# Replicating the silu rows of a modulation by a DRAM round trip instead of TensorE products with diagonals

## The chip, the cores and the metric

The kernel runs on one core of a Trainium2 chip. The metric is device time in microseconds for one execution of the whole program; lower is better. The time before is the median of three runs, 1604.51 us (1602.8 to 1605.22). Everything below is read from one profiled execution.

## The reference, cut to what matters

A two-layer diffusion backbone works on 512 latent tokens and 256 context tokens with 1024 channels. Each layer scales and shifts its inputs by a modulation, which comes from one conditioning vector for the latent tokens (`c`) and one for the context tokens (`c_ctx`):

```python
silu_c, silu_cc = jax.nn.silu(c), jax.nn.silu(c_ctx)
for layer in range(DEPTH):
    mod = jnp.split((silu_c @ w_ada[layer] + b_ada[layer])[:, None, :], 6, axis=-1)
    mod_c = jnp.split(silu_cc @ w_ada[layer] + b_ada[layer], 6, axis=-1)
    a_lat = modulate(rms_norm(h, g[0]), mod[0], mod[1])
    a_ctx = modulate(rms_norm(hc, g[0]), mod_c[0], mod_c[1])
    ...   # projections and attention, gated residual, squared-ReLU MLP
```

The change concerns only how `silu_c` and `silu_cc`, 1024 numbers each, are brought into a form that VectorE can use.

## The kernel before, in words

**Two forms of silu.** `silu` is a tile of 128 partitions by 8 by 2: channel 128 k + p of vector s stands in partition p at [k, s]. TensorE uses this form directly for the first eight units of the modulation weights (`modulation_rows`, L1899). All the other units of the modulation (12 early ones in the first layer's input projection, the rest later) are computed on VectorE as a dot product along the free dimension: each partition holds a transposed weight row of 1024 channels and multiplies it by `silu_rows`, in which every partition holds the whole of silu (128 partitions by 2 by 1024, L3368 and L3382). So `silu_rows` has to be a copy of the 1024 numbers in every one of 128 partitions.

**How `silu_rows` is made before.** VectorE multiplies the identity (from `kons`, the loaded constants) by columns of silu into four blocks of four diagonals (`silu_diag`, L4056, 128 by 512 each). TensorE multiplies a matrix of ones by each block (`spread`, L1887), which puts the row into every partition of a PSUM bank, and VectorE copies the four banks to `silu_rows` (`spread_rows`, L4080).

**The opening.** SyncE's queue (SPq) issues all loads in a written order: columns and constants, the latent rows `h` (two loads of 1 MB), then first_raw 0, the first weight unit (raw, L1064), first_raw 1 and 2, the context rows, first_raw 3, 4, 5, the second weight unit, first_raw 6 and 7, the small tables (L1283, L1284). first_raw j, 1 MB, is the modulation weight for channel block j. Issue 7 waits for `modulation_rows(0)`. The queue then waits for all eight `modulation_rows` before it goes on with the further weights (L1286).

TensorE's order is written out in `opening` (its part is printed below): spread 0 and 1, `modulation_rows(0)`, spread 2, `modulation_columns(0)`, spread 3, `modulation_rows(1)`, and from j = 2 a loop of `modulation_rows(j)` (waits for first_raw j and for the count of finished modulation blocks to reach j - 1), `turn_first(j, 0)` (four transposes of normalised rows), `first_unit(j - 2, 0)` (the first weight unit's products for channel block j - 2, four token tiles in three passes) and `modulation_columns(j)`. Then come the last blocks and the same for the context tokens (s = 1).

ScalarE computes exp for silu, the squares of the latent rows (`first_square`, L2217), normalises one tile, splits the first weight unit (`split_hi`, L2186), and then in each step copies the modulation row (L2847), copies and rounds activations (`first_group`, L2329, L2859). VectorE makes silu, the diagonals, the roots of the norms, the copies of the spread rows, the modulation values (`first_mods`, L4087, L4088), the low part of the weights (`split_lo`, L2967) and of the activations (`first_lo`, L4106). After its part of `opening` it does two small sums, waits for `silu_rows` and starts `input_projection`, whose first work is the products L3368 with `silu_rows`; behind them in its order stands the low part of weight unit 2 (L2967), which TensorE needs when it comes to that unit. The first products' weights come from SPq (L1064) into the two `raw` slots.

Of the kernel before, what the change touches and what calls it, by code (L numbers as in the profile page):

```python
# [15 lines left out]
F32 = mybir.dt.float32  # L16
# [3 lines left out]
ALU = mybir.AluOpType  # L20
# [3 lines left out]
P = 128  # L24
D = 1024
KT = D // P
# [61 lines left out]
def build(nc, x, ctx, cols, rows, consts, tables, na_bias, w_ada, w_ada_t, w_ff1, w_ff2, w_in_even,  # L88
# [32 lines left out]
    with ExitStack() as stack:  # L121
# [3 lines left out]
        def place(name, shape, dt, offset=None):  # L125
            size = int(np.prod(shape[1:])) * (2 if dt == BF16 else 4)
            if offset is None:
                offset = at[0]
                at[0] += (size + 31) // 32 * 32
            return nc.alloc_sbuf_tensor_at(name, shape, dt, offset=offset)  # L130
# [66 lines left out]
        silu_diag = place("silu_diag", [P, 4, 4, P], F32, C + 24 * KB)  # L197
# [46 lines left out]
        token_rows = nc.dram_tensor("token_rows", (FF_CHUNKS, 7, P, 2, HALF), F32, kind="Internal").ap()  # L244
        h_rows = nc.dram_tensor("h_rows", (P, NT, D), F32, kind="Internal").ap()
# [139 lines left out]
        s_sdg = sem("silu_diagonal_ready")  # L385
        s_spread = sem("silu_spread")
        s_srow = sem("silu_rows_copied")
# [926 lines left out]
        def _(pe):  # L1314
# [569 lines left out]
            def spread(i):  # L1884

                pe.wait_ge(s_sdg, i + 1)
                pe.matmul(bank(i), ones, silu_diag[:, i, :, :].rearrange("p a b -> p (a b)"),  # L1887
                          start=True, stop=True).then_inc(s_spread, 1)

# [31 lines left out]
            def first_unit(k, s):  # L1921

                pe.wait_ge(s_lo, W_IN0 + 1)
                if k == 0:
                    pe.wait_ge(s_srow, 4) if s == 0 else pe.wait_ge(s_mods0, KT)
                wait_split_activations("pre00", k, s)
                for t in tiles(s):
                    a = slice(P * t, P * t + P)
                    last = three_pass(bank(product_bank(G_IN0 + t), UW), (ahi[:, k, a], alo[:, k, a]),
                                      (whi[0][:, k, :], wlo[0][:, k, :]), k == 0, k == KT - 1)  # L1930
                    if k == KT - 1:
                        last.then_inc(s_g, 1)

            def opening():

                spread(0)
                spread(1)
                modulation_rows(0)
                spread(2)
                modulation_columns(0)  # L1940
                spread(3)
# [234 lines left out]
        def _(act):  # L2176
# [666 lines left out]
            act.activation(sexp[:, :], colv[:, C_C:C_C + 2 * KT], ACT.Exp, scale=-1.0).then_inc(s_ac, 1)  # L2843
            def modulation_rows(j):

                act.wait_ge(s_adap, j + 1)
                act.activation(modrow[j % 2][:, :], bank(7 - j % 2, UW), ACT.Copy).then_inc(s_modrow, 1)  # L2847
# [13 lines left out]
            def opening():  # L2861
# [14 lines left out]
                first_group(KT - 1, 0)  # L2876
                for k in range(KT):
                    first_group(k, 1)
# [70 lines left out]
        def _(dve):  # L2949
# [1103 lines left out]
            dve.wait_ge(s_kons, 16)  # L4053
            for i in range(4):
                col = silu[:, 4 * (i % 2):4 * (i % 2) + 4, i // 2]
                dve.tensor_tensor(silu_diag[:, i, :, :], ident.unsqueeze(1).broadcast_to([P, 4, P]),  # L4056
                                  col.unsqueeze(2).broadcast_to([P, 4, P]), ALU.mult).then_inc(s_sdg, 1)
# [18 lines left out]

            def spread_rows(i):

                dve.wait_ge(s_spread, i + 1)
                dve.tensor_copy(silu_rows[:, i // 2, 512 * (i % 2):512 * (i % 2) + 512], bank(i)).then_inc(s_srow, 1)  # L4080
# [28 lines left out]
            def opening():  # L4109
# [3 lines left out]
                spread_rows(0)  # L4113
                spread_rows(1)
                spread_rows(2)
                first_mods(0)
                spread_rows(3)
# [21 lines left out]
            dve.wait_ge(s_srow, 4)  # L4139
# [116 lines left out]
```

## Time and profile before

| what | before |
|---|---|
| median of three runs | 1604.51 us (1602.8 to 1605.22) |
| profiled execution, its own time | 1604.59 us |
| span of the profiled execution | 1602.8 us |
| TensorE busy | 1560.3 us (97%) |
| VectorE busy | 1282.7 us (80%) |
| ScalarE busy | 846.0 us (53%) |
| DMA, mean over the span | 138 GB/s |
| DMA in the first fortieth (40 us) | 359 GB/s, 16 engines at 8 tenths |

The profiled execution's time (1604.59 us) is the span (1602.8 us) and 1.8 us around it, and agrees with the median. The span is cut into stretches below; times "at" a point are microseconds from its start. A weight load row (PEld) runs beside the product rows (PE). "x4" merges four instructions, and the time is then from the first's start to the last's end. The DMA share is that of the core's 16 DMA engines.

### The profile page before, as it was taken

Reading aid. Unit: us, or ns where it says so; the run is one execution under the profiler, and the core shown is the slowest. Engines: PE = TensorE matmul, PEld = TensorE weight load, DVE = VectorE, ACT = ScalarE, POOL = GpSimd, SP = SyncE. Lnnn points to the kernel's source line nnn. Section 1 sums busy time; section 2 is a strip of 40 time slices with the busy share of each in tenths; the row PEclk is TensorE's granted clock in tenths of the full one; section 3 lists DMA queues with packets and bytes.
Section 4 is the critical chain, followed back from the end, with each engine's and each line's share of the span. In section 5 each row is a group of like instructions: output and inputs, shape, how many; then the busy total and the mean of one; then the engine's idle time right before and its main releaser. Section 6 shows DMA issues by size and latency. Waiting matters only on the chain. (4 is left out here: it accounts for less than half of the span.)

```text
span 1602.8 us, 24946 instructions
## 1 busy us (share of the span) xinstructions
PE 1560.3 (97%) x9392; PEld 1351.1 (84%) x9392; DVE 1282.7 (80%) x2047; ACT 846.0 (53%) x1515; POOL 156.8 (10%) x171
## 2 busy tenths in 40 slices
PE   7999999999999999999999999999999899999997
PEld 4999888878779999998888778988878778888886
DVE  5889777776789888889989688876784688787778
ACT  5443366766476455565444566226674655554452
POOL 1000176332000000000000000003340000000000
PEclk9999999999999999999999999999999999999999
DMA  8533522002506556688853313443023132222221
GB/s 359 191 132 110 164 52 59 11 19 112 223 27 224 188 187 221 217 283 322 310 190 99 122 59 139 171 158 106 28 80 110 66 115 105 106 105 106 105 80 53
DMA packets 55990, 220.95 MB, mean 138 GB/s; under 512 B 6208, under 2 KB 19392, under 8 KB 41024
## 3 DMA queue, kind: packets, MB, share of 16 engines
q1 hardware_dynamic: 55872, 219.37, 39.1%
q8 instruction: 75, 1.23, 0.3%
q14 instruction: 43, 0.35, 0.1%
HBM read 181.33 MB, written 27.26 MB: 130 GB/s over the span
## 5 line engine op out<-in xcount | busy, mean ns | idle before, releaser
L1471 PE MATMUL ps<-whi,ahi 128*128 128x256 f32 (+1 forms) x496 | 149.0, 300 | 2.0 <-DVE alo L4106 1.6
L1473 PE MATMUL ps<-whi,alo 128*128 128x256 f32 (+1 forms) x496 | 147.1, 297 | 0.0
L1472 PE MATMUL ps<-wlo,ahi 128*128 128x256 f32 (+1 forms) x496 | 147.1, 296 | 0.0
L1473 PE MATMUL ps<-ahi,wlo 128*128 128x512 f32 (+2 forms) x368 | 138.6, 377 | 0.0
L1838 PE MATMUL ps<-whi,tok_hi 128*128 128x512 f32 x336 | 131.7, 392 | 0.2 <-DVE tok_lo L3709 0.2
L1838 PE MATMUL ps<-whi,tok_lo 128*128 128x512 f32 x336 | 130.8, 389 | 0.0
L1838 PE MATMUL ps<-wlo,tok_hi 128*128 128x512 f32 x336 | 130.7, 389 | 0.0
L1471 PE MATMUL ps<-ahi,whi 128*128 128x512 f32 (+1 forms) x336 | 128.4, 382 | 2.4 <-DVE wlo L2967 1.9
L1472 PE MATMUL ps<-alo,whi 128*128 128x512 f32 (+1 forms) x336 | 127.9, 381 | 0.0
L2678 ACT ACTIVATE whi<-down_land 128x1024 fp32r<-128x1024 f32 x56 | 59.3, 1059 | 103.2 <-PE ps L1838 89.9
L3382 DVE SCALAR_TENSOR_TENSOR ada_junk<-mod_raw,silu_rows 128x1024 bf16<-128x1024 f32 x80 | 97.7, 1222 | 11.0 <-DMA mod_raw<-in_w_ada_t 8.0
L1471 PEld LDWEIGHTS ps<-whi,ahi 128*128 128x128 f32 x496 | 94.7, 191 | 5.4 <-issue 2.9
L3465 DVE TENSOR_REDUCE nmax<-ps 128x1 f32<-128x768 f32 (+1 forms) x96 | 74.4, 776 | 29.4 <-PE ps L1523 28.6
L1472 PEld LDWEIGHTS ps<-wlo,ahi 128*128 128x128 f32 x496 | 94.8, 191 | 2.4
L1473 PEld LDWEIGHTS ps<-whi,alo 128*128 128x128 f32 x496 | 94.8, 191 | 2.5
L3705 DVE TENSOR_TENSOR wlo<-down_land,whi 128x1024 fp32r<-128x1024 f32 x56 | 68.5, 1223 | 28.9 <-ACT whi L2678 28.7
L1473 PEld LDWEIGHTS ps<-ahi,wlo 128*128 128x128 f32 x368 | 69.5, 189 | 11.5
L1838 PEld LDWEIGHTS ps<-whi,tok_hi 128*128 128x128 f32 x336 | 63.1, 188 | 14.4 <-issue 1.4
L1814 PE MATMUL ps<-t_hi,whi 128*128 128x384 f32 x224 | 74.9, 334 | 0.2 <-ACT snap L2657 0.2
L1471 PEld LDWEIGHTS ps<-ahi,whi 128*128 128x128 f32 x336 | 63.4, 189 | 13.6 <-DVE wlo L2967 2.4
L1814 PE MATMUL ps<-t_hi,wlo 128*128 128x384 f32 x224 | 74.8, 334 | 0.0
L1814 PE MATMUL ps<-t_lo,whi 128*128 128x384 f32 x224 | 74.8, 334 | 0.0
(362 smaller groups left out, 4339.7 us busy)
## 6 DMA issues: line engine op xcount, KB each, us to landing
raw<-in_w_ff SPq DMA_DIRECT2D x48, 1024.0 KB, 4.8
tok_in<-token_rows SPq DMA_DIRECT2D x56, 384.0 KB, 3.5
mod_raw<-in_w_ada_t SPq DMA_DIRECT2D x16, 1024.0 KB, 6.0
down_land<-in_w_ff SPq DMA_DIRECT2D x32, 512.0 KB, 5.7
token_rows<-hs SPq DMA_DIRECT2D x40, 384.0 KB, 3.5
raw<-in_w_ada_t SPq DMA_DIRECT2D x12, 1024.0 KB, 4.8
mod_raw<-in_w_ada_t SPq DMA_DIRECT2D x24, 512.0 KB, 5.8
raw<-in_w_in_odd SPq DMA_DIRECT2D x9, 1024.0 KB, 5.1
```

Of the source, the lines that this page charges most:

```text
L1471: pe.matmul(dst, lhs[0], rhs[0], start=first, stop=False)
L1472: pe.matmul(dst, lhs[0], rhs[1], start=False, stop=False)
L1473: return pe.matmul(dst, lhs[1], rhs[0], start=False, stop=last)
L1814: last = pe.matmul(dst, w_[:, k, a], x_[:, k, :], start=opens and k == 0 and i == 0, stop=k == 3 and i == 2, skip_group_check=name in ("p6 ...
L1838: ins = pe.matmul(dst, x_[m % 4][:, k, a], w_[:, k, :], start=first and not chained and k == 0 and j == 0, stop=last and k == 1 and j == 2 ...
L2678: act.activation(down_slot(m)[0], down_source(name, c), ACT.Copy).then_inc(s_dhi, 1)
L3382: dve.scalar_tensor_tensor(out=ada_junk[:, :], in0=weights, scalar=1.0, in1=silu_rows[:, s, :], op0=ALU.mult, op1=ALU.mult, accum_out=mods ...
L3465: dve.tensor_reduce(nmax[:, s % 4:s % 4 + 1], ps[:, 1024 * (s % 2):1024 * (s % 2) + width], AX.X, ALU.max, negate=True).then_inc(s_mx, 1)
L3705: dve.tensor_tensor(lo, down_source(name, c), hi.bitcast(F32), ALU.subtract).then_inc(s_dlo, 1)
```

## The change

The four diagonal products, their TensorE products, their PSUM copies and the three semaphores around them go. ScalarE, right after its exp, waits for `silu` and issues a transfer of the tile to a DRAM tensor `silu_stream` laid out k, s, p: neighbouring channels lie in neighbouring partitions, so each element of 4 bytes goes to DRAM by itself (the two k, s neighbours of one partition are 512 bytes apart there), 2048 of them. Later, in ScalarE's part of `opening`, between `first_group(7, 0)` and `first_group(0, 1)`, `silu_back` waits for that transfer and issues two transfers, one for each s, each of which reads the eight rows of 128 channels (512 bytes each) once for every partition: 512 KB each, 1 MB in all. VectorE's wait before `input_projection` is now for all three transfers (a count of 48). TensorE no longer waits for `silu_rows` before its first product.

```diff
--- before.py
+++ after.py
@@ -194,7 +194,6 @@
         G = at[0]
         gate = place("gate", [P, 2, D], F32)
         silu_rows = place("silu_rows", [P, 2, D], F32, G)
-        silu_diag = place("silu_diag", [P, 4, 4, P], F32, C + 24 * KB)
         gate_first = place("gate_first", [P, 2, D], F32, A + 28 * KB)
         S2 = at[0]
         at[0] += 12 * KB
@@ -242,6 +241,7 @@
         in_hi0 = place("in_hi0", [P, KT, UW], F32R, C + 40 * KB)
         in_lo0 = place("in_lo0", [P, KT, UW], F32R, C + 8 * KB)
         token_rows = nc.dram_tensor("token_rows", (FF_CHUNKS, 7, P, 2, HALF), F32, kind="Internal").ap()
+        silu_stream = nc.dram_tensor("silu_stream", (KT, 2, P), F32, kind="Internal").ap()
         h_rows = nc.dram_tensor("h_rows", (P, NT, D), F32, kind="Internal").ap()
 
         token_hi = [ahi[:, 2 * j:2 * j + 2, SEQ:TOK] for j in range(4)]
@@ -382,9 +382,7 @@
         s_mod = sem("mods_ready")
         s_mods0 = sem("first_mods_ready")
         s_silu = sem("silu_ready")
-        s_sdg = sem("silu_diagonal_ready")
-        s_spread = sem("silu_spread")
-        s_srow = sem("silu_rows_copied")
+        s_srow = sem("silu_rows_moved")
         s_ada = sem("modulation_unit_done")
         s_block = sem("block_product_done")
         s_part_hi = sem("up_block_hi_done")
@@ -1881,12 +1879,6 @@
             pe.wait_ge(s_kons, 16)
             pe.wait_ge(s_silu, 2)
 
-            def spread(i):
-
-                pe.wait_ge(s_sdg, i + 1)
-                pe.matmul(bank(i), ones, silu_diag[:, i, :, :].rearrange("p a b -> p (a b)"),
-                          start=True, stop=True).then_inc(s_spread, 1)
-
             def modulation_rows(j):
 
                 r = raw_of_ada[j]
@@ -1921,8 +1913,8 @@
             def first_unit(k, s):
 
                 pe.wait_ge(s_lo, W_IN0 + 1)
-                if k == 0:
-                    pe.wait_ge(s_srow, 4) if s == 0 else pe.wait_ge(s_mods0, KT)
+                if (k, s) == (0, 1):
+                    pe.wait_ge(s_mods0, KT)
                 wait_split_activations("pre00", k, s)
                 for t in tiles(s):
                     a = slice(P * t, P * t + P)
@@ -1933,12 +1925,8 @@
 
             def opening():
 
-                spread(0)
-                spread(1)
                 modulation_rows(0)
-                spread(2)
                 modulation_columns(0)
-                spread(3)
                 modulation_rows(1)
                 turn_first(0, 0)
                 modulation_columns(1)
@@ -2841,6 +2829,17 @@
 
             act.wait_ge(s_small, 16)
             act.activation(sexp[:, :], colv[:, C_C:C_C + 2 * KT], ACT.Exp, scale=-1.0).then_inc(s_ac, 1)
+            act.wait_ge(s_silu, 1)
+            act.dma_start(silu_stream.rearrange("k s p -> p (k s)"), silu[:, :, :].rearrange("p k s -> p (k s)"),
+                          allow_slow_non_contiguous=True).then_inc(s_srow, 16)
+
+            def silu_back():
+
+                act.wait_ge(s_srow, 16)
+                for s in range(2):
+                    act.dma_start(silu_rows[:, s, :].rearrange("p (k n) -> p k n", n=P),
+                                  silu_stream[:, s, :].partition_broadcast(P)).then_inc(s_srow, 16)
+
             def modulation_rows(j):
 
                 act.wait_ge(s_adap, j + 1)
@@ -2874,6 +2873,7 @@
                         split_hi_part(W_IN0 + 1, 2 * j - 10)
                         split_hi_part(W_IN0 + 1, 2 * j - 9)
                 first_group(KT - 1, 0)
+                silu_back()
                 for k in range(KT):
                     first_group(k, 1)
 
@@ -4050,11 +4050,6 @@
                               ALU.mult).then_inc(s_silu, 1)
             dve.wait_ge(s_silu, 1)
             dve.tensor_copy(silu32[:, :, 0:2], silu[:, :, :]).then_inc(s_silu, 1)
-            dve.wait_ge(s_kons, 16)
-            for i in range(4):
-                col = silu[:, 4 * (i % 2):4 * (i % 2) + 4, i // 2]
-                dve.tensor_tensor(silu_diag[:, i, :, :], ident.unsqueeze(1).broadcast_to([P, 4, P]),
-                                  col.unsqueeze(2).broadcast_to([P, 4, P]), ALU.mult).then_inc(s_sdg, 1)
             gains = colv[:, C_G:C_G + 64]
             link(dve.tensor_scalar(gains, gains, RSTD_GAIN, None, ALU.mult))
             link(dve.tensor_scalar(subc[:, :], colv[:, C_SUB:C_SUB + 1], 1.0 - LAM_INIT, None, ALU.mult))
@@ -4073,11 +4068,6 @@
                 dve.wait_ge(s_ac, 2)
                 link(dve.tensor_tensor(neglam[:, :], lamt[:, 1:2], lamt[:, 0:1], ALU.subtract))
                 link(dve.tensor_scalar(neglam[:, :], neglam[:, :], -LAM_INIT, None, ALU.add))
-
-            def spread_rows(i):
-
-                dve.wait_ge(s_spread, i + 1)
-                dve.tensor_copy(silu_rows[:, i // 2, 512 * (i % 2):512 * (i % 2) + 512], bank(i)).then_inc(s_srow, 1)
 
             def first_mods(j):
 
@@ -4110,11 +4100,7 @@
 
                 pre_root("pre00", 0)
                 pre_root("pre00", 2)
-                spread_rows(0)
-                spread_rows(1)
-                spread_rows(2)
                 first_mods(0)
-                spread_rows(3)
                 split_lo(W_IN0)
                 for j in range(1, KT):
                     if j == KT - 1:
@@ -4136,7 +4122,7 @@
 
             opening()
             lambda_sums()
-            dve.wait_ge(s_srow, 4)
+            dve.wait_ge(s_srow, 48)
             input_projection(0, W_IN0)
 
             for t in range(NTL - 1):
```

## Rows read from the trace of the kernel before

**Rows 1.** The page, busy time and share of each engine.

```profile
PE 1560.3 (97%) x9392; PEld 1351.1 (84%) x9392; DVE 1282.7 (80%) x2047; ACT 846.0 (53%) x1515; POOL 156.8 (10%) x171
```

**Rows 2.** Windows: length, busy us of PE, PEld, DVE, ACT, POOL; clock; DMA share; GB/s.

```profile
3.60:35.60 32.00, 27.09 (x200) 16.58 (x200) 18.20 (x48) 18.02 (x30) 3.34 (x3) 1.00 1.02 419
35.60:55.00 19.40, 17.66 (x156) 15.60 (x157) 14.48 (x37) 10.58 (x27) 2.61 (x2) 1.00 0.56 211
```

**Rows 3.** Timeline, 0 to 20 us: start, length, engine, line, operation, [idle before <-releaser].

```profile
3.62 0.18 DVE L4049 TENSOR_TENSOR silu<-colv,sexp 128x16 f32<-128x16 f32 x1
...
3.92 2.49 DVE L4056 TENSOR_TENSOR silu_diag<-kons,silu 128x512 f32<-128x512 f32 x4
...
4.75 3.75 PE L1887 MATMUL ps<-silu_diag,kons 128*128 128x512 f32 x4 [4.75 <-DVE silu_diag L4056]
...
6.75 1.06 ACT L2217 ACTIVATE junk<-h 128x1024 bf16<-128x1024 f32 x1 [3.77 <-DMA h<-in_x]
...
15.40 1.90 ACT L2186 ACTIVATE whi<-raw 128x2048 fp32r<-128x2048 f32 x1
...
16.43 2.05 PE L1887 MATMUL ps<-silu_diag,kons 128*128 128x512 f32 x2
...
18.41 1.66 PE L1899 MATMUL ps<-first_raw,silu 128*32 128x256 f32 x16
...
18.52 0.69 DVE L4080 COPY silu_rows<-ps 128x512 f32<-128x512 f32 x1 [1.49 <-PE ps L1887]
...
19.13 2.28 DVE L2967 TENSOR_TENSOR wlo<-raw,whi 128x2048 fp32r<-128x2048 f32 x1
```

**Rows 4.** L1274, the issues of first_raw 6 and 7, one each, with time to landing.

```profile
L1274 SPq DMA_DIRECT2D first_raw<-in_w_ada x1: 2107/2107/2107, 9.4 to 9.4; - x1
...
DMA to landing us min/median/max: 26.2/26.2/26.2
...
L1274 SPq DMA_DIRECT2D first_raw<-in_w_ada x1: 328/328/328, 13.8 to 13.8; - x1
...
DMA to landing us min/median/max: 24.3/24.3/24.3
```

**Rows 5.** Timeline, 32 to 40 us, modulation rows on PE and the values before.

```profile
32.03 0.23 DVE L4088 TENSOR_SCALAR scl<-mods,colv 128x2 f32<-128x2 f32 x1
...
35.76 1.07 PE L1899 MATMUL ps<-first_raw,silu 128*32 128x256 f32 x16 [0.60 <-DVE scl L4088]
...
39.12 1.07 PE L1899 MATMUL ps<-first_raw,silu 128*32 128x256 f32 x16
```

**Rows 6.** DMA: windows 5:35, 45.9:47.5, 1087:1102 (two lines) and 38.5:40 (queue: packets, MB, share).

```profile
DMA packets 2047, 12.65 MB, mean 422 GB/s; under 512 B 191, under 2 KB 191, under 8 KB 816
...
DMA packets 84, 0.69 MB, mean 430 GB/s; under 512 B 0, under 2 KB 0, under 8 KB 0
...
DMA packets 1832, 1.52 MB, mean 101 GB/s; under 512 B 363, under 2 KB 1831, under 8 KB 1831
...
q1 hardware_dynamic: 1831, 1.50, 41.7%
...
q1 hardware_dynamic: 17, 0.01, 2.0%
```

**Rows 7.** Timeline, 44 to 48 us, where ScalarE turns to the context tokens.

```profile
44.45 0.55 ACT L2329 ACTIVATE tmp<-ps,mods,scl 128x256 f32<-128x256 f32 x1
...
46.24 0.42 DVE L4106 TENSOR_TENSOR alo<-tmp,ahi 128x256 fp32r<-128x256 f32 x1
...
47.06 0.36 PE L1471 MATMUL ps<-whi,ahi 128*128 128x256 f32 x1
```

**Rows 8.** Timeline, 54 to 75 us, first use of silu_rows to weight unit 2.

```profile
54.93 1.22 DVE L3368 SCALAR_TENSOR_TENSOR ada_junk<-raw,silu_rows 128x1024 bf16<-128x1024 f32 x1
...
68.26 2.29 DVE L2967 TENSOR_TENSOR wlo<-raw,whi 128x2048 fp32r<-128x2048 f32 x1
...
74.67 0.36 PE L1471 MATMUL ps<-whi,ahi 128*128 128x256 f32 x1
```

## The prediction

> **What bounds the kernel now.** I read the page first: TensorE is busy 97% of the span [rows 1], and nothing in the diff touches the work behind the opening, so the change can only move the time at which the opening hands over. Next I cut the opening into windows. In the first, from 3.6 to 35.6 us, the DMA engines are full (share 1.02, 419 GB/s) while TensorE's products are busy 27.1 of 32.0 us; in the second the DMA share is 0.56 [rows 2]. So I asked which load TensorE meets just as it lands. Load 6 of first_raw is issued at 9.4 and lands 26.2 us later, at 35.6; load 7 lands at 13.8 + 24.3 = 38.1 [rows 4]. TensorE's products on load 6 start at 35.76 after an idle time of 0.60 us [rows 5]. The trace names a VectorE scl as releaser, but the code waits there for five modulation blocks, and the fifth was finished with the scl that starts at 32.03 [rows 5]; what came last is the load. The products on load 7 start at 39.12 [rows 5], one microsecond after it lands, because TensorE's own loop takes 3.36 us a step. **So up to 35.6 us the stream of loads sets the pace, and from there TensorE's loop does.** Whatever is saved before 35.6 us is worth nothing unless load 6 comes sooner, and whatever delays load 6 is paid in full.
>
> **What is removed.** (a) Four VectorE products with the identity, 2.49 us together, from 3.92 on [rows 3]. VectorE has nothing else then, since the squares on ScalarE begin at 6.75, after the first latent rows have landed [rows 3]: worth 0. (b) Spread 0 and 1 on TensorE, 3.75 us from 4.75 [rows 3], while TensorE has nothing to work on: 0. (c) Spread 2 and 3. The last takes 2.05 us from 16.43, and only then do the products on load 1 start, at 18.41 [rows 3]; they can start up to 2 us sooner. (d) The four copies out of PSUM. The last, at 18.52, stands in front of the low part of the first weight unit, which starts at 19.13 [rows 3], while its high part was ready at 15.40 + 1.90 = 17.30: up to 1.8 us sooner. (c) and (d) run in parallel, so together they move the start of the loop by nearly 2 us, not 4. But at 35.6 us the loop waits for load 6 again and the 2 us become idle time: 0 at the end. If the cover of load 6 were gone, about 1.9 us would be the gain.
>
> **What is added on the way out.** The transfer of silu to DRAM is 2048 elements of 4 bytes, 128 for each DMA engine, issued at about 4 us, right behind the silu that ends at 3.80 [rows 3]. It comes on ScalarE's queue, so it stands beside the load stream and not behind it, and the 16 engines have no spare time until load 6 is in [rows 2]. If an engine takes turns between the two queues, one packet each, then the 2047 - 191 = 1856 load packets of the window from 5 to 35 us [rows 6], 116 for each engine, let about 116 of the 128 elements through before load 6 lands. What one costs no row shows; the nearest are these. The only 4-byte packets of this trace are the completion writes of the loads, 191 in the window from 5 to 35 us, which moved 12.65 MB; at the 430 GB/s of a window without them that would take 29.42 us [rows 6]. The other 0.58 us, times 16 engines, over 191 packets, is 49 ns each, an upper value for them since 4 KB packets take part of it. A packet of 1 KB or of a completion in the band moves takes 0.417 x 15 x 16 / 1831 = 55 ns on average, and a packet of 576 bytes in the tail of the tables 0.020 x 1.5 x 16 / 17 = 28 ns [rows 6]. I take 40 ns, between the last and the first, since both are of the same small kind: 116 x 0.040 = **4.6 us** later for load 6. Ends: nothing, if small packets fit into the gaps of the big ones; and 110 ns, twice the band moves' packet, if a 4-byte write into DRAM costs a read besides: 116 x 0.110 = 12.8 us.
>
> The Trainium skill, "DMA: Bandwidth & Descriptors", section "Measured (HBM→SBUF, 128 partitions, SWDGE, issued from GpSimd)", puts a small packet at about 10.5 ns; an estimate from that page would be 128 x 0.0105 = 1.3 us, so a time of about 1606. The same page, in "Specifications", says that under 512 bytes the engine does a read-modify-write, which speaks against the change and for the upper end; no row here shows such a write.
>
> The issue itself stands on ScalarE between the exp and the first square at 6.75 [rows 3], about 2.8 us of room. An issue on SPq with nothing in its way took 0.33 us, one behind a full queue 2.1 us [rows 4]. Both are hidden: 0. Behind it on ScalarE wait the squares, the roots and so all normalised rows, which matters in a rival.
>
> **What is added on the way back.** ScalarE waits for the outward transfer (by then about 44.5 us and later than the whole load stream, so it has landed) and issues two transfers before the copy at 44.45 [rows 7]. Two issues of 0.33 to 0.5 us make that copy up to 1.0 us late. Its rounding ends 1.0 us after its start, at 45.45, and VectorE takes the result only at 46.24, TensorE at 47.06 [rows 7]: 0.8 us of cover on VectorE, and the other 0.2 us fall into the time before 47.06. I take 0; without the cover, 1.0. The two transfers are 2048 packets of 512 bytes, 128 for each engine; at no more than the 55 ns of rows 6 that is 7.0 us of every engine, beside 19.4 us of which the loads fill 0.56 [rows 2]. Issued at about 45.5, they land by about 53 to 57.5. VectorE wants them at 54.93 [rows 8], so it may wait up to 2.6 us. Behind that wait stand the products with silu_rows and the low part of weight unit 2 (68.26 to 70.55), which TensorE takes up at 74.67 [rows 8]: 4.1 us of cover, so 0. A shift of the opening moves all of these alike.
>
> **The sum.** 0 for all that is removed, +4.6 for the outward transfer, 0 for the return: 1604.6 of the profiled execution + 4.6 = 1609.2. The profiled execution is the median of the runs within 0.1 us, so I predict 1609.1.
>
> **The rivals.**
> 1. *Small packets are nearly free* (the one that ends on the other side: not slower). Place: the DMA engines before load 6; it decides if an element costs under 28 ns, since 116 x 28 = 3.2 us. For it: the 28 ns of the 576-byte packets, most of which is their bytes; the engine's bytes, not its packets, fill the stream. Against it: 49 and 55 ns [rows 6]. Time: 1604.6 to 1607.8; where load 6 is not delayed at all the 2 us saved still end in the wait for it, 1604.6, or at best 1602.7. The Trainium skill's 10.5 ns would put the time in here. 0.36.
> 2. *A 4-byte write into DRAM is dear*, 60 to 110 ns and more: +7 to +13 us, 1611.6 to 1617.4. Nothing in the trace shows a small write into DRAM, so only the far bound speaks. 0.11.
> 3. *ScalarE is held by its own issue.* SPq's queue shows that an issue can be held (2.1 us, rows 4), and this one brings 128 elements for each engine at once. If half of them must be taken first, at one for each load packet (30 us / 116 = 0.26 us, and 0.04 of its own), the issue lasts 64 x 0.30 = 19 us, the first square starts at 23 instead of 6.75, and with some 5 us of room ahead of the first transposes the opening ends 11 us later: about 1616. Against it: the queue of SPq took more than ten loads before it was held. 0.06.
> 4. *The return is late*: VectorE waits more than 4.1 us beyond 54.93 and TensorE waits for weight unit 2. It would have to land after 59, 14 us after its issue; two loads of 1 MB lie beside it. 1611 with the outward cost. 0.03.
> 5. *A real gain*, over 3.2 us: load 6 would have to be no bound, and both spread products and copies would have to count. Rows 4 and 5 exclude nearly all of it. 0.03.
> The forecast itself, an element at 28 to 60 ns, +3.2 to +7 us, has 0.41.
>
> **The numbers.** A measurement of this kernel tells about 0.2%, 3.2 us, from no change. Slower by more: 0.41 + 0.11 + 0.06 + 0.03 = 0.61; within: 0.36; faster by more: 0.03. The range from 1603.5 to 1616 holds the forecast, nearly all of rivals 1 and 4 and part of 2 and 3. Cases of both kinds hold much of the chance: the forecast's own range is 1607.8 to 1611.6.
>
> **What would show it.** In the changed profile: over 2000 more packets under 512 bytes before 40 us, and load 6 landing near 40 instead of 35.6, with an idle TensorE of several microseconds just before its products; loads 0 to 5 late by a growing amount; the first square still at 6.75 (else rival 3); the products on load 1 near 16.6; VectorE's first product with silu_rows by 62 us, and TensorE starting weight unit 2 without a wait; then the same work at a constant shift to the end. I am wrong if load 6 lands within 3 us of 35.6, if ScalarE is idle until far beyond 6.75, or if the shift arises after 40 us.

## The result, and the profile after

The changed kernel takes 1606.82 us (median of 18 runs, 1605.71 to 1608.8) and the kernel before 1604.62 (18 runs, 1602.8 to 1605.76): a ratio of 1.0015, 95% interval [1.0009, 1.0022], so 2.2 to 2.4 us slower. That lies clear of zero, but under the 0.2% that the prediction called the limit, on the side to which it had given 0.36. The forecast was 1609.1: its direction is there, and so is the transfer that it named as the cause, but its size is about double.

The profiled execution took 1607.81 us with a span of 1606.0, which is 3.2 more than before. Of these, 2.0 arise in the opening, as shown below; at 700 us the same work is still 2.01 us late (702.59 against 700.58), and the rest comes later, in one execution each, and is no more than executions of one kernel differ. First the page (busy time by engine; packets; the new queue).

```profile
PE 1555.5 (97%) x9384; PEld 1350.2 (84%) x9384; DVE 1276.0 (79%) x2039; ACT 846.0 (53%) x1515; POOL 157.7 (10%) x171
...
DMA packets 60134, 222.01 MB, mean 138 GB/s; under 512 B 8304, under 2 KB 23536, under 8 KB 45168
...
q10 hardware_dynamic: 4144, 1.06, 0.3%
```

Against [rows 1], 4.8 us of TensorE's busy time are gone and so are 6.7 us of VectorE's. The kernel is slower all the same, which is the first thing to learn from it: busy time that is removed and time that is gained are two things. The windows that [rows 2] had:

```profile
3.60:35.60 32.00, 19.85 (x177) 14.00 (x178) 11.60 (x37) 15.58 (x27) 3.34 (x3) 1.00 1.03 389
35.60:55.00 19.40, 17.99 (x162) 16.03 (x161) 12.74 (x33) 11.71 (x24) 3.54 (x2) 1.00 0.82 300
```

In the first the DMA engines are as full as before (1.03), yet they move 389 GB/s where they moved 419. This is the loss: 30 GB/s over 32 us are 0.96 MB, or 2.3 us at the old rate. Here is where the loss shows, first in the issue views of load 6 and of the outward transfer (duration in ns, start, then the time to landing), then in the timeline (start, length, engine, line, operation).

```profile
L1272 SPq DMA_DIRECT2D first_raw<-in_w_ada x1: 2327/2327/2327, 10.0 to 10.0; - x1
...
DMA to landing us min/median/max: 27.6/27.6/27.6
```

```profile
L2833 ACTq DMA_DIRECT2D silu_stream<-silu x1: 418/418/418, 3.8 to 3.8; - x1
...
DMA to landing us min/median/max: 37.1/37.1/37.1
```

```profile
3.78 0.42 ACTq L2833 DMA_DIRECT2D silu_stream<-silu  x1
...
7.28 1.06 ACT L2205 ACTIVATE junk<-h 128x1024 bf16<-128x1024 f32 x1 [4.35 <-DMA h<-in_x]
...
18.60 1.94 PE L1891 MATMUL ps<-first_raw,silu 128*32 128x256 f32 x16 [1.30 <-DMA first_raw<-in_w_ada]
...
34.09 1.07 PE L1891 MATMUL ps<-first_raw,silu 128*32 128x256 f32 x16
...
37.78 1.07 PE L1891 MATMUL ps<-first_raw,silu 128*32 128x256 f32 x16 [0.27 <-DMA first_raw<-in_w_ada]
...
41.15 1.07 PE L1891 MATMUL ps<-first_raw,silu 128*32 128x256 f32 x16
...
45.95 1.00 ACTq L2840 DMA_DIRECT2D silu_rows<-silu_stream  x2
47.08 0.57 ACT L2317 ACTIVATE tmp<-ps,mods,scl 128x256 f32<-128x256 f32 x1 [0.50 <-PE ps L1910]
...
49.09 0.36 PE L1469 MATMUL ps<-whi,ahi 128*128 128x256 f32 x1
...
56.96 1.22 DVE L3368 SCALAR_TENSOR_TENSOR ada_junk<-raw,silu_rows 128x1024 bf16<-128x1024 f32 x1
...
66.90 1.92 ACT L2174 ACTIVATE whi<-raw 128x2048 fp32r<-128x2048 f32 x1 [7.00 <-DMA raw<-in_w_in_even]
...
76.69 0.36 PE L1469 MATMUL ps<-whi,ahi 128*128 128x256 f32 x1
```

Load 6 lands at 10.0 + 27.6 = 37.6 instead of 35.6 [rows 4], its products start at 37.78 instead of 35.76 [rows 5], the next at 41.15 instead of 39.12, the context tokens' products at 49.09 instead of 47.06 [rows 7], VectorE's first product with silu_rows at 56.96 instead of 54.93, TensorE's second weight unit at 76.69 instead of 74.67 [rows 8]. From 36 us to this point everything is 2.02 or 2.03 us late, and nothing is added there. The outward transfer, 8 KB, is on its way for 37.1 us and lands at 40.9, later than load 6.

Load 6 is not the only load that is late, nor the first. The issue views of loads 0 and 3, first before (L1274), then changed (L1272):

```profile
L1274 SPq DMA_DIRECT2D first_raw<-in_w_ada x1: 467/467/467, 2.6 to 2.6; - x1
DMA to landing us min/median/max: 9.1/9.1/9.1
...
L1274 SPq DMA_DIRECT2D first_raw<-in_w_ada x1: 468/468/468, 5.5 to 5.5; - x1
DMA to landing us min/median/max: 18.8/18.8/18.8
...
L1272 SPq DMA_DIRECT2D first_raw<-in_w_ada x1: 467/467/467, 2.6 to 2.6; - x1
DMA to landing us min/median/max: 11.0/11.0/11.0
...
L1272 SPq DMA_DIRECT2D first_raw<-in_w_ada x1: 525/525/525, 5.7 to 5.7; - x1
DMA to landing us min/median/max: 21.5/21.5/21.5
```

| load | 0 | 1 | 2 | 3 | 4 | 5 | 6 | 7 |
|---|---|---|---|---|---|---|---|---|
| lands before | 11.7 | 16.7 | 19.2 | 24.3 | 26.8 | 30.7 | 35.6 | 38.1 |
| lands changed | 13.6 | 18.5 | 21.7 | 27.2 | 29.8 | 32.5 | 37.6 | 40.1 |
| later by | 1.9 | 1.8 | 2.5 | 2.9 | 3.0 | 1.8 | 2.0 | 2.0 |

The delay does not grow load by load: nearly all of it is there when load 0 lands. TensorE's loop is late with the loads. Its products on load 5 start at 34.09 instead of 31.73, and it stands only 0.27 us for load 6, where it stood 0.60 before [rows 5]. So two chains end within 0.27 us of each other here, load 6 and a loop that the earlier loads, and slower groups of products behind them (explained below), had already made late; with load 6 alone in time, TensorE would have come to it at 37.51, still 1.75 us late (an estimate from these rows).

The queues of the window from 24 to 28 us tell how (packets, MB, share of the 16 engines' time):

```profile
q1 hardware_dynamic: 203, 1.51, 98.3%
q10 hardware_dynamic: 203, 0.00, 2.9%
```

One element for one packet of the loads, exactly the turn-taking that was assumed; other windows of 4 us between 12 and 36 us have, loads first, 202/202, 249/249, 294/294, 226/227 and 232/231. By its own records an element costs 0.029 x 4 x 16 / 203 = 9 ns. Over 5 to 35 us it is 11 ns (0.038 x 30 x 16 / 1641).

### The profile page after: what moved, and what is told of

Read it like the earlier page. It is cut to its first block and busy times, and to the rows that moved or that the text cites. A ratio compares the mean times of both kernels' runs of the same rounds, so it can differ in the third digit from the quotient of the medians.

```text
span 1606.0 us, 24925 instructions
## 1 busy us (share of the span) xinstructions
PE 1555.5 (97%) x9384; PEld 1350.2 (84%) x9384; DVE 1276.0 (79%) x2039; ACT 846.0 (53%) x1515; POOL 157.7 (10%) x171
## 3 DMA queue, kind: packets, MB, share of 16 engines
q1 hardware_dynamic: 55872, 219.37, 39.1%
## 5 line engine op out<-in xcount | busy, mean ns | idle before, releaser
L1469 PEld LDWEIGHTS ps<-ahi,whi 128*128 128x128 f32 x336 | 63.5, 189 | 13.5 <-DVE wlo L2967 2.3
```

The lines of the kernel that those rows point to most:

```text
L1469: pe.matmul(dst, lhs[0], rhs[0], start=first, stop=False)
```

## The experiments

Times are medians against that of the kernel before, measured beside them; ratios come with 95% intervals. Landing times and rows are from one execution of each kernel. Diffs with line names of the changed kernel unless one says that it is made on the kernel before.

**1. The same transfer in 128 runs of 64 bytes.**

```
-  act.dma_start(silu_stream.rearrange("k s p -> p (k s)"), ...)
+  act.dma_start(silu_stream.rearrange("k s p -> (k s p)").rearrange("(p e) -> p e", p=P), ...)
```

> The changed kernel with the outward transfer laid out partition by partition, so that it is 128 runs of 64 bytes (8 for each DMA engine) instead of 2048 of 4 bytes; the return is unchanged, so silu_rows holds the channels in another order and the modulation of the later units is wrong. Theory A (the 4-byte elements delay the load stream): load 6 of first_raw lands near 35.7 instead of 37.6, the shift at the first product with silu_rows falls from +2.0 to about 0, and the time is 1604.6 (ratio to before 1.000). Rival B (the outward issue on ScalarE, the return or the removed TensorE work cost the 2 us): the time stays at 1606.8 (1.0014).

1605.51 against 1604.82, 1.0003 [0.9994, 1.0012]. The kernel leaves the channels in another order and is otherwise the changed one. Load 6 lands at 9.6 + 26.0 = 35.6 and its products start at 35.72: cutting the same 8 KB into elements was the whole delay of the loads. But a new wait shows, in the timeline:

```profile
56.38 1.23 DVE L3368 SCALAR_TENSOR_TENSOR ada_junk<-raw,silu_rows 128x1024 bf16<-128x1024 f32 x1 [1.18 <-DMA silu_rows<-silu_stream]
...
66.75 1.91 ACT L2174 ACTIVATE whi<-raw 128x2048 fp32r<-128x2048 f32 x1 [8.71 <-DMA raw<-in_w_in_even]
...
69.16 0.39 PE L1469 MATMUL ps<-whi,ahi 128*128 128x256 f32 x1 [1.14 <-ACT stage L2405]
...
76.24 0.36 PE L1469 MATMUL ps<-whi,ahi 128*128 128x256 f32 x1
```

VectorE waits 1.18 us for the return. These products release the weight buffer into which the next load goes; its issue starts at 61.45 (before at 59.98), that load lands about 2 us late (ScalarE's high part starts at 66.75, before at 64.65), the copies queued behind it on ScalarE are late, and TensorE waits 1.14 us for a bank and begins weight unit 2 1.57 us later than before (76.24 against 74.67). The prediction gave this wait 4.1 us of cover, counted on the low part of weight unit 2; the tighter path goes over the buffer's release. In the changed kernel that path was just missed: the return landed at 57.0, when VectorE came to it.

**2. The elements late**, behind the copy of modulation row 7, when the loads of the opening are in.

```
   modulation_rows(j)
+  if j == KT - 1:
+      silu_out()      # the outward transfer, moved here
   first_group(j - 1, 0)
```

> The changed kernel with the outward transfer, unchanged in form, issued on ScalarE behind its copy of modulation row 7 (about 40.5 us), when the load stream has ended. Theory A: load 6 lands near 35.6, nothing is late before 44 us; the outward transfer lands 3 to 5 us after its issue, so ScalarE's wait in front of the return costs 0 to 2 us, and the return lands before 57: time 1604.6 to 1606 (1.000 to 1.001). Rival C (the elements cost by themselves wherever they stand): 1606.8. Rival D (the removed products are worth up to 2 us once nothing delays the loads): 1602.7 (0.9988).

1620.73, 1.0100 [1.0086, 1.0114]: none of the theories had this. Up to 44 us nothing is late. Then, in the timeline, the issue of the return, and the first work behind it:

```profile
58.41 1.00 ACTq L2843 DMA_DIRECT2D silu_rows<-silu_stream  x2
59.53 0.56 ACT L2317 ACTIVATE tmp<-ps,mods,scl 128x256 f32<-128x256 f32 x1 [14.75 <-issue]
```

The elements, issued at 40.2, needed 18.2 us, and ScalarE stood waiting for them before it could issue the return. Beside them went fewer loads than in the opening. The queues from 40 to 58.4 us:

```profile
q1 hardware_dynamic: 704, 3.41, 81.1%
q10 hardware_dynamic: 2064, 0.01, 9.3%
```

That is 13 ns of engine time for an element by its own record (0.093 x 18.4 x 16 / 2064), so the records do not hold the 18.2 us. 935 elements were done by 46 us, 195 from 46 to 52, and 934 from 52 to 58: in the middle both queues nearly stood. A window of 2 us (columns as above, the last is GB/s) and its queues:

```profile
46.00:48.00 2.00, 1.31 (x12) 1.11 (x10) 0.56 (x2) 0.00 (x0) 0.00 (x0) 1.00 1.02 41
```

```profile
q1 hardware_dynamic: 19, 0.08, 86.2%
q10 hardware_dynamic: 24, 0.00, 16.1%
```

19 load packets and 24 elements in 32 us of engine time, 41 GB/s, where the kernel before moved 414 in the same two microseconds: the DMA share says "full" and little moves. The cost of such elements is not a price apiece. Why both queues stood is open.

**3. Kernel before, with the outward transfer added** and read by nobody.

```
+ act.wait_ge(s_silu, 1)
+ act.dma_start(silu_stream.rearrange("k s p -> p (k s)"), silu ...).then_inc(s_strm, 16)
```

> The kernel before, with its diagonals and products, and only the outward transfer of 2048 elements added; nobody reads it. Theory A with no worth in what is removed: the same +2.0 to +2.3 as the whole change, 1606.7 (1.0013). If the removed work had hidden a part of the cost, more: up to +4, 1608.6 (1.0025). Rival B (the return costs): 1604.6.

1608.37, 1.0021 [1.0012, 1.0030], +3.5 us: the transfer alone makes a loss, and no smaller one than the whole change.

```profile
L1276 SPq DMA_DIRECT2D first_raw<-in_w_ada x1: 2854/2854/2854, 9.8 to 9.8; - x1
DMA to landing us min/median/max: 28.0/28.0/28.0
```

Load 6 lands at 9.8 + 28.0 = 37.8, 2.2 us late. The remaining microsecond is TensorE's: it stands for load 3, and its granted clock falls.

```profile
27.19 1.30 PE L1902 MATMUL ps<-first_raw,silu 128*32 128x256 f32 x16 [1.67 <-DMA first_raw<-in_w_ada]
```

```profile
25.00:30.00 5.00, 3.33 (x30) 2.51 (x29) 0.97 (x3) 1.44 (x3) 0.00 (x0) 0.79 1.01 415
```

A part of that window was granted 1.2 GHz, and the products on load 6 start at 38.79, a microsecond after it landed. So the loop, and not the load, was last there.

**4. A second outward transfer** behind the first.

```
+ act.dma_start(silu_stream2.rearrange("k s p -> p (k s)"), silu ...).then_inc(s_strm, 16)
```

> The changed kernel with a second outward transfer like the first, to a DRAM tensor that nobody reads, issued right behind it. Theory A with turns (each DMA engine takes one element for each packet of the load stream, so the first transfer already takes all turns until the stream ends): load 6 still lands near 37.6, the second transfer's elements run after about 40 us, and the time stays within 1 us of the changed kernel, 1606.8 to 1607.8 (1.0014 to 1.0020). Rival E (elements are taken as they come, and each costs): load 6 lands near 39.6, time 1608.8 (1.0026).

1618.12, 1.0087 [1.0073, 1.0101], +13.5 us. Load 6 landed at 39.1, near rival E's 39.6 and not at theory A's 37.6, but that is no part of the 13.5: TensorE came to load 6 only at 49.53, without a wait (before at 35.76, 13.8 us sooner). The loss is the issue:

```profile
4.23 17.12 ACTq L2838 DMA_DIRECT2D silu_stream<-silu  x1
21.39 1.06 ACT L2207 ACTIVATE junk<-h 128x1024 bf16<-128x1024 f32 x1 [18.48 <-issue]
```

The first issue took 0.42 us, the second held ScalarE for 17.12, and the first square started at 21.39. Rival 3 of the prediction exists, one transfer further on; it had put 19 us, a square at 23 and a time of about 1616.

**5. 1024 elements of 8 bytes.**

```
+  act.dma_start(silu_stream.rearrange("k s p -> (k s p)").rearrange("(k p s) -> p k s", p=P, s=2), ...)
```

> The changed kernel with the outward transfer laid out k, p, s: 1024 elements of 8 bytes, 64 turns for each DMA engine, instead of 2048 of 4 bytes (the return then brings the channels in another order, so the modulation of the later units is computed with a wrong order). Theory A2 (one element for each load packet, and each turn delays the load stream by about 19 ns whatever its size): the outward transfer ends after 64 load packets of each engine, near 23 us, and load 6 lands at 35.6 + 64 x 0.019 = 36.8; time 1605.7 to 1606.0 (ratio 1.0007). Rival F (the cost goes by bytes or is fixed for the transfer): load 6 at 37.6, time 1606.8 (1.0014).

1607.47, 1.0015 [1.0006, 1.0024] (this kernel too leaves the channels in another order). The transfer took 22.0 us and landed at 25.8, so half the turns, as expected (though near 23 was expected for it); load 6 landed at 9.5 + 28.1 = 37.6, as late as with all of them. **Not proportional to the number**: the same 2.0 us are now 31 ns for each of 64 turns. Nor does the cost go by the bytes or come with every transfer, since experiment 1 sends the same 8 KB without any. Where the time goes is seen in the DMA view of 2 to 42 us, GB/s in 40 slices of 1 us, first the kernel before, then the changed one, then this one.

```profile
GB/s 221 172 385 418 410 434 430 459 401 442 426 418 410 426 426 426 385 401 422 438 426 434 410 418 426 434 401 401 426 434 426 418 426 386 353 151 20 16 0 77
```

```profile
GB/s 225 88 385 381 422 410 431 418 352 434 402 320 410 377 385 402 426 398 344 394 348 311 320 336 410 443 402 418 418 393 443 402 418 418 402 447 313 249 57 1
```

```profile
GB/s 225 156 406 393 422 414 447 418 410 418 410 303 222 418 394 435 443 353 419 410 369 107 336 377 426 442 434 401 426 451 401 401 434 451 418 401 351 189 27 16
```

In the last one, the slices from 13 to 15 us (303, 222) and from 22 to 25 (369, 107, 336) lack 0.30 + 0.46 = 0.76 MB against before, 1.8 of the 2.0 us. In the changed kernel the lack is spread further, 0.46 MB until 18 us and 0.46 from 18 to 26, and from 26 to 34 us, with 58 elements for each engine still to come (931 / 16), the rate is nearly that of before (416 GB/s on average against 421). Of the kernels without 4- or 8-byte elements into DRAM in their opening none goes under 375 from 12 to 26 us.

**6. The 64-byte runs, late** (edit 1 and edit 2 together).

> The kernel with the outward transfer issued late on ScalarE (about 40.2 us), but packed to 128 runs of 64 bytes; the order of silu_rows is changed. With 2048 elements at that place the transfer took 18.2 us and the loads beside it nearly stood still from 46 to 52 us. Theory G (a burst of 2048 small writes into DRAM drains slowly, 5 to 8 ns each over all engines, and holds the loads): with 128 runs it lands within 5 us, ScalarE waits 1 us at most, and the time is 1604.6 to 1606. Rival H (any write at this place, in front of the wait, is slow): ScalarE waits over 10 us again, 1615 or more.

1605.33, 1.0004 [0.9995, 1.0013]; out in 3.8 us. This one has nothing extra in the opening, and shows what the removed work is worth there:

```profile
35.81 1.07 PE L1891 MATMUL ps<-first_raw,silu 128*32 128x256 f32 x16 [1.32 <-DMA first_raw<-in_w_ada]
```

TensorE's products on load 5 start at 31.06 instead of 31.73, 0.67 us earlier, and it waits 1.32 us for load 6 instead of 0.60, since that lands at 9.3 + 26.3 = 35.6 as ever. (VectorE waited 0.43 us for the return, and TensorE began unit 2 at 75.16, 0.49 late, as in experiment 1.)

**7. Turned on TensorE first**: one transpose makes 16 rows of 128 values, one VectorE copy brings them out of PSUM, and 16 runs of 512 bytes go out. It computes all that the changed kernel does.

```
+ pe.transpose(ps[0:2 * KT, 0:P], silu[:, :, :].rearrange("p k s -> p (k s)"), ident).then_inc(s_turned, 1)
+ dve.tensor_copy(silu_turned[:, :], ps[0:2 * KT, 0:P]).then_inc(s_turned, 1)
- act.dma_start(silu_stream.rearrange("k s p -> p (k s)"), ...)
+ act.dma_start(silu_stream.rearrange("k s p -> (k s) p"), silu_turned[:, :])
```

> The changed kernel, complete in its results, with silu turned once on TensorE (one transpose to 16 rows of 128 channels, one VectorE copy) at about 4 us, so that the outward transfer is 16 runs of 512 bytes. Theory A: it takes one turn for each engine, load 6 lands near 35.6, and the time is that of the packed layout, 1605 to 1605.5 (ratio 1.000 to 1.0005), against 1606.8 of the changed kernel. Rival B (the return or the rest of the change costs the 2 us): 1606.8.

1604.83, 1.0001 [0.9992, 1.0010]: 2 us better than the changed kernel, and the time of the kernel before again. Its outward transfer landed 4.9 us after its issue, load 6 at 9.4 + 26.2 = 35.6, TensorE waited 0.47 us for it, VectorE not at all at 54.98, and unit 2 began at 74.72 (before 74.67).

**8. Kernel before, the four spreads ahead of row 0, and load 6 issued ahead of the second weight unit.**

```
- first_loads([3, 4, 5]); straight(9, 10); first_loads([6, 7])
+ first_loads([3, 4, 5]); first_loads([6]); straight(9, 10); first_loads([7])
- modulation_rows(0); spread(2); modulation_columns(0); spread(3)
+ spread(2); spread(3); modulation_rows(0); modulation_columns(0)
```

> The kernel before with its diagonals, but all four spread products in front of the first modulation rows (TensorE is idle there), their copies earlier on VectorE, and load 6 of first_raw issued in front of the second weight unit. Theory (the wait for load 6 is the bound at 35.6 us, behind it TensorE's steps of 3.36 us; a TensorE that has been kept busy runs the early products at full speed): products on load 1 near 17, on load 3 at its landing, near 24.4, on load 6 near 34.4 without a wait, on load 7 near 38.2 instead of 39.1; time 1603.7 (0.9994). Rival (load 6 is no bound, or another chain takes over): 1604.6.

1604.43, 0.9997 [0.9989, 1.0006]: no gain that can be told. Load 6 landed at 7.3 + 25.9 = 33.2 and nobody waited for it, but the products on load 7 began at 38.84 against 39.12. The products on load 0, right after the four spreads, took 1.07 us; those on load 1 took 1.94, and the reason stands in a window:

```profile
16.00:18.00 2.00, 1.40 (x14) 0.72 (x17) 1.07 (x3) 1.29 (x1) 0.00 (x0) 0.50 1.03 430
```

TensorE had stood from 13 to 15.5 us and was then granted 0.50, the 1.2 GHz level, until past 22 us. So with the load out of the way the loop is the bound, and of the 2 us that seemed free 0.28 are left on load 7: the groups up to load 2's products ran at the lower clock.

**9 to 11. Kernel before, plus 2048 small pieces of another kind**, on ScalarE's queue at the place of the outward transfer: 4 bytes from SBUF to SBUF, 4 bytes from DRAM to SBUF, and 64 bytes from SBUF to DRAM.

```
+ act.dma_start(silu_apart[:, :, 0], silu ...)                        (9)
+ act.dma_start(cols_apart[:, :], cols[:, 0:4 * KT:2], ...)           (10)
+ act.dma_start(kons_stream.rearrange("r p c -> p r c"), kons[:, 0:256] ...)   (11)
```

> The kernel before, complete, with one more transfer at about 4 us on ScalarE's queue: 2048 elements of 4 bytes like the outward transfer, but from SBUF into SBUF instead of into DRAM; VectorE waits for it in front of the input projection, nobody reads it. The same transfer into DRAM cost 3.5 us and made load 6 land at 37.8 instead of 35.6. Theory T (the turns beside the load packets cost, wherever they write): load 6 lands near 37.7, time 1607 to 1608.5. Theory D (small writes into DRAM cost, a turn as such next to nothing): load 6 lands within 0.5 us of 35.6, no stretch of the stream under 380 GB/s, time 1604.6 to 1605.5.

> The kernel before with 2048 elements of 4 bytes read from DRAM (every second column of the loaded columns) into SBUF at about 4 us; VectorE waits for it in front of the input projection, nobody reads it. Theory T: load 6 near 37.7, time 1607 to 1608.5. Theory D (only writes into DRAM): load 6 within 0.5 us of 35.6, time 1604.6 to 1605.5. If small accesses to DRAM in either direction cost: load 6 near 37 and dips in the stream's rate.

> The kernel before with 2048 runs of 64 bytes (128 KB of the constants) written to DRAM at about 4 us, runs of one partition 8 KB apart, nobody reads them. By bytes alone the stream is held 0.3 us (131 KB at 420 GB/s). Theory D1 (what costs is a write that is too small for DRAM, 4 or 8 bytes): load 6 at 35.9 to 36.3, time 1605 to 1605.5. Theory D2 (what costs is the number of separate writes into DRAM): load 6 near 37.8 again, time 1607 to 1608.5.

| pieces | load 6 lands (before 35.6) | median, before | ratio |
|---|---|---|---|
| 4 B, SBUF to SBUF | 9.8 + 26.9 = 36.7 | 1605.78, 1604.53 | 1.0006 [0.9997, 1.0015] |
| 4 B, DRAM to SBUF | 10.5 + 27.3 = 37.8 | 1606.03, 1604.53 | 1.0007 [0.9997, 1.0016] |
| 64 B, SBUF to DRAM | 9.9 + 26.1 = 36.0 | 1605.37, 1604.53 | 1.0005 [0.9995, 1.0014] |

The issue view of load 6 in experiment 11, and TensorE there at load 3:

```profile
L1276 SPq DMA_DIRECT2D first_raw<-in_w_ada x1: 2163/2163/2163, 9.9 to 9.9; - x1
DMA to landing us min/median/max: 26.1/26.1/26.1
...
25.02 1.07 PE L1902 MATMUL ps<-first_raw,silu 128*32 128x256 f32 x16 [1.47 <-DMA first_raw<-in_w_ada]
```

64-byte runs in the same number, with sixteen times the bytes, delay load 6 by 0.4 us, of which their 0.13 MB are 0.3; 4-byte elements written to the same memory from the same place delay it by 2.2 (experiment 3). So the number of pieces is not what costs. What does is the size of a piece, or where the pieces go: the 4-byte elements of 128 partitions lie side by side in one row of 512 bytes in DRAM, the 64-byte runs are spread over 128 KB, and no run takes these two apart. It is not writing alone either. Reads of 4 bytes delay load 6 by as much, 2.2 us, and elements inside SBUF by 1.1, though neither shows the deep slices of experiment 5; the expectation that only writes into DRAM cost is wrong. The three times can't be told from that of the kernel before. In experiment 11 the loop is later than load 6: after the wait of 1.47 us for load 3, TensorE starts on load 7 at 40.02, 0.90 us late.

## Why the prediction was right or wrong

**What bounds the kernel: right, but not by load 6 alone.** The stream of loads sets the pace until 35.6 us. Experiments 6 and 7 show TensorE ready and waiting for load 6; with the whole stream late by some 2 us, 2.2 to 2.4 came out at the end. But "whatever delays load 6 is paid in full" leaves out the earlier loads: in the changed kernel TensorE stood 0.27 us for load 6, and not the several microseconds that were predicted, because the late loads 0 and 1, and groups of products at longer durations behind them, had already made it late.

**Removed work at zero: right, for half of the reason.** In (c) the prediction had the products on load 1 start near 16.6. They started at 18.60, since load 1 itself landed at 18.5 (before 16.7). Where load 1 was in time, in experiment 7, they did start at 16.79, 1.62 us sooner than before; but from there to the products on load 2, at 21.30 (before 21.61), every group was longer: 1.94, 1.12, 0.85 and 1.10 us against 1.66, 0.66, 0.61 and 0.63, together 1.45. On load 3 TensorE was 0.18 us later than before (25.19 against 25.01), so nothing of the 1.62 us was left. TensorE had stood from 13.8 to 15.55, where before the spread products kept it at work, and in experiment 8 sixteen products that took the same 1.94 us stand in a window granted 0.50, the 1.2 GHz level. (In experiment 7 and in the changed kernel the clock's column still reads 1.00 there, so that the clock was the reason rests on the durations.) It is not the same in every execution: experiment 6 stood as long, but its groups took 1.93, 1.12, 0.64 and 0.63 us, and 0.67 us were left, which became idle time before load 6. So the prediction's zero is right; that the saved time would become idle time is right only in part.

**The outward transfer at 40 ns an element: this step failed.** Much of the mechanism held: own queue, one for one with the load packets, 112 elements for each engine before load 6 landed (1788 / 16; 116 were expected, at the old rate), load 6 late, and the time with it. The term measured 2.0 us and not 4.6, some 18 ns for each turn. By its own sign the prediction is wrong here: load 6 landed within 3 us of 35.6. The 40 ns were taken between rows of 28 and 49 to 55 ns, none of which is an element like this one. Element by element the records give 9 to 11 ns. The Trainium skill's figure for a small packet ("DMA: Bandwidth & Descriptors", section "Measured (HBM→SBUF, 128 partitions, SWDGE, issued from GpSimd)", 10.5 ns) was measured on loads, and these records agree with it; but an estimate from it, 112 x 10.5 = 1.2 us, would have been little more than half of the measured 2.0. What was wrong more deeply is the form of the term, count times price. The loads were to be late "by a growing amount", and they were 1.9, 1.8, 2.5, 2.9, 3.0, 1.8 and 2.0 us late; half as many elements cost as much (experiment 5), in stretches of a low rate that come at certain times. That the right direction came with half the size is owed in part to luck in the choice of 40 ns, since a price for each element does not describe what happened.

The same page of the Trainium skill, in "Specifications", has the engine do a read-modify-write under 512 bytes. No cost of that kind shows at 64 bytes here: 2048 runs of 64 bytes delayed load 6 by 0.4 us, mostly their bytes. 4- and 8-byte pieces cost much more, but reads of 4 bytes cost as much as writes (2.2 us each), and no run shows a read-modify-write. Why the low stretches come when they do, and why load 0 is already 1.9 us late when the mean rate has lost only 0.35 MB by 14 us (0.8 us), is open.

**The return: right here, with a wrong cover.** Its issues took 1.00 us on ScalarE and moved nothing, as said (49.09 is 2.03 late like everything). It landed at 46.4 + 10.6 = 57.0, within the predicted 53 to 57.5, and VectorE did not wait. But the cover of 4.1 us was not there: experiment 1 turned a wait of 1.18 us into 1.14 on TensorE and 1.57 at unit 2, over the buffer's release. That it cost nothing in the changed kernel and in experiment 7 was close: the return landed at 57.0 and 54.9, just as VectorE came to it (56.96 and 54.98).

**The rivals.** Rival 1 had an element under 28 ns, 1604.6 to 1607.8: this is what came, though as a cost of 2.2 us, not as "nearly free". Rival 2 is excluded in the opening (18 ns for each turn). In experiment 2 the elements took 18.2 us, which is 142 ns of the engines' time for each (18.2 x 16 / 2048), but their records hold 13 ns, so this too is no price of a write. Rival 3 did not occur with one transfer (0.42 us, first square at 7.28) and occurred with two. Rivals 4 and 5 did not occur.

## What to carry to other kernels

Before a small transposed row goes to DRAM beside loads that set the pace, turn it into long runs (one transpose, or any order of 64 bytes or more): 4- and 8-byte elements slowed the loads beside them while the DMA share still read full, so read the GB/s, and the landing of every load and not only of the one that is met just as it lands. Don't issue a second many-element transfer from an engine that has work to do. And when a wait is given cover, follow what the waiting instructions release, buffers above all, not only what they compute.

## What the runs showed of the hardware that was not expected

- 2048 4-byte writes into DRAM, issued at 40.2 us beside 3.41 MB of loads, took 18.2 us, and for 2 us of them the loads ran at 41 GB/s; one for one with the packets of the opening's loads they cost these 2.0 us altogether.
- 1024 writes of 8 bytes cost as much as 2048 of 4 (load 6 at 37.6 in both), and 2048 of 64 bytes a fifth (36.0). 2048 reads of 4 bytes cost as much as the writes (37.8 in experiments 3 and 10), the same inside SBUF half (36.7).
- The issuing engine is free after 0.42 us with the first transfer of 128 elements for each DMA engine, and held 17.12 us by the second.
- Taking small work from an almost idle TensorE made the next groups slower: four groups took 5.01 us in experiment 7 and 4.32 in experiment 6 instead of 3.56, some at the durations of the 1.2 GHz level.
